# A two-layer transformer trunk on one core: state-space preparation moved from its own stage into the attention stage, DF scaling and y's gate into the scan loop, y's last norm into the merge stage

### Which function is being tuned?

```python
# DF branch
df_out = rmsnorm(df_o, df_subln) * (1.0 - lam_init)
# state-space branch: x, B, C through a depthwise convolution of 3 taps, then silu
xbc = silu(depthwise_conv(concatenate([s_x, s_b, s_c]), ssm_conv_w, ssm_conv_b))
xs, bm, cm = split(xbc)
dt = softplus(s_dt + ssm_dt_bias)          # 4 heads, 2 directions
A = -exp(ssm_a_log)
y_f, h_f = ssd_chunked(xs, dt[fwd], A[0], bm, cm, h0[fwd])
y_b, h_b = ssd_chunked(rev(xs), rev(dt[bwd]), A[1], rev(bm), rev(cm), h0[bwd])
y = y_f + rev(y_b) + ssm_d * xs
ssm_out = rmsnorm(y * silu(s_z), ssm_norm)
# merge
gates = sigmoid(gate_logits)               # 4 branches x 1024
out = sum_n(gates[n] * (br[n] @ w_branch[n])) @ w_out
```

### What does the change do?

The convolution, its silu, silu(z) and dt (softplus and the product with A) are computed by VectorE and ScalarE between the pairs of the attention stage, in place in `sx` and `sz` and in a part of `h`; the convolution is cut into 8 pieces, one every third pair. The silu uses tanh of half the argument, with the half taken into the taps. In the state-space stage one gate half instead of three stands ahead of the loop (`EARLY`), so two more stand in or behind it. The two DF reciprocals and scalings stand behind steps 2 and 4 of the loop. y's D term is fused into the first addition of each tile, and the gate with silu(z) is applied tile by tile. The norm of y is computed in the merge stage, with its sums of squares laid out as 4 quarters of 160 tokens over the partitions. The splits of the last two branch chunks come after it.

```diff
 
-    return t * P if t < NT - 1 else SAMPLE + 2
+    return SX_S + t * P if t < NT - 1 else SX_P
+
+
+class StepParts:
+
+
+    def __init__(self, g):
+        a, b = g["h"][:, 6, SAMPLE:T], g["h"][:, 7, SAMPLE:T]
+
+        def tiles(x):
+            return x.rearrange("p (a b) -> p a b", a=NT)
+
+        self.u, self.n, self.l = (tiles(a[:, 40 * i:40 * i + 40]) for i in range(3))
+        self.dt, self.a8 = (tiles(b[:, 40 * i:40 * i + 40]) for i in range(2))
+        self.ea, self.taps = b[:, 80:88], b[:, 88:104]
 
 
...
+            def prepare(i):
+
+                if i >= 2 and i % 3 == 2 and (i - 2) // 3 < len(pieces):
+                    n = (i - 2) // 3
+                    act.wait_ge(conv_arg, n + 1)
+                    act.activation(tanh_[:, 0:pieces[n][2]], arg[:, 0:pieces[n][2]], ACT.Tanh).then_inc(conv_tanh, 1)
+                if Z_FIRST <= i < Z_FIRST + 2 * len(z_pieces) and (i - Z_FIRST) % 2 == 0:
+                    n = (i - Z_FIRST) // 2
+                    a, z = z_pieces[n]
+                    act.wait_ge(sx_ready, len(pieces))
+                    if n:
+                        act.wait_ge(sz_ready, n)
+                    act.activation(z_part[:, :, 0:z - a], sz[:, :, a:z], ACT.Tanh, scale=0.5).then_inc(z_tanh, 1)
+                if i == DT_FIRST + 1:
+                    act.activation(sp_.ea, vec[:, V_ALOG:V_ALOG + 8], ACT.Exp)
+                    act.wait_ge(dt_arg, 1)
+                    act.activation(sp_.n, sp_.n, ACT.Exp).then_inc(dt_exp, 1)
+                if i == DT_FIRST + 3:
+                    act.wait_ge(dt_one, 1)
+                    act.activation(sp_.l, sp_.n, ACT.Ln).then_inc(dt_ln, 1)
+
...
+
+            def prepare(i):
+
+                if i >= 1 and i % 3 == 1 and (i - 1) // 3 < len(pieces):
+                    n = (i - 1) // 3
+                    c, first, w = pieces[n]
+                    if n == 0:
+                        chain.link(v, v.tensor_scalar(sp_.taps, vec[:, V_CW:V_CW + 16], 0.5, None, ALU.mult))
+                    else:
+                        v.wait_ge(sx_ready, n)
+                    tap = [sp_.taps[:, 4 * j + c:4 * j + c + 1] for j in range(4)]
+                    near = [sx[:, c, first - 1 + j:first - 1 + j + w] for j in range(3)]
+                    chain.link(v, v.tensor_scalar(arg[:, 0:w], near[0], tap[0], tap[3], ALU.mult, ALU.add))
+                    chain.link(v, v.scalar_tensor_tensor(out=arg[:, 0:w], in0=near[1], scalar=tap[1], in1=arg[:, 0:w], op0=ALU.mult, op1=ALU.add))
+                    v.scalar_tensor_tensor(out=arg[:, 0:w], in0=near[2], scalar=tap[2], in1=arg[:, 0:w],
+                                           op0=ALU.mult, op1=ALU.add).then_inc(conv_arg, 1)
+                if i >= 3 and i % 3 == 0 and (i - 3) // 3 < len(pieces):
+                    n = (i - 3) // 3
+                    c, first, w = pieces[n]
+                    v.wait_ge(conv_tanh, n + 1)
+                    v.scalar_tensor_tensor(out=sx[:, c, first:first + w], in0=tanh_[:, 0:w], scalar=1.0, in1=arg[:, 0:w],
+                                           op0=ALU.add, op1=ALU.mult).then_inc(sx_ready, 1)
+                if Z_FIRST < i <= Z_FIRST + 2 * len(z_pieces) and (i - Z_FIRST) % 2 == 1:
+                    n = (i - Z_FIRST) // 2
+                    a, z = z_pieces[n]
+                    v.wait_ge(z_tanh, n + 1)
+                    v.scalar_tensor_tensor(out=sz[:, :, a:z], in0=z_part[:, :, 0:z - a], scalar=1.0, in1=sz[:, :, a:z],
+                                           op0=ALU.add, op1=ALU.mult).then_inc(sz_ready, 1)
+                if i == DT_FIRST:
+                    chain.link(v, v.tensor_tensor(sp_.u, g["dtr"][:], vec[:, V_DTB:V_DTB + 8].unsqueeze(1).broadcast_to([P, NT, 8]), ALU.add))
+                    chain.link(v, v.tensor_scalar(sp_.n, sp_.u, -1.0, None, ALU.mult))
+                    v.tensor_tensor(sp_.n, sp_.u, sp_.n, ALU.min).then_inc(dt_arg, 1)
+                if i == DT_FIRST + 2:
+                    v.wait_ge(dt_exp, 1)
+                    v.tensor_scalar(sp_.n, sp_.n, 1.0, None, ALU.add).then_inc(dt_one, 1)
+                if i == DT_FIRST + 4:
+                    v.wait_ge(dt_ln, 1)
+                    chain.link(v, v.scalar_tensor_tensor(out=sp_.dt, in0=sp_.u, scalar=0.0, in1=sp_.l, op0=ALU.max, op1=ALU.add))
+                    chain.mark(v.scalar_tensor_tensor(out=sp_.a8, in0=sp_.dt, scalar=-1.0, in1=sp_.ea.unsqueeze(1).broadcast_to([P, NT, 8]),
+                                                      op0=ALU.mult, op1=ALU.mult))
 
...
-        EARLY = 3
+        EARLY = 1
...
-            act.activation(ea[:], vec[:, V_ALOG:V_ALOG + 8], ACT.Exp)
-            act.wait_ge(dt_arg, 1)
-            act.activation(dte[:], dtn[:], ACT.Exp).then_inc(dt_exp, 1)
-            act.activation(thz, sz[:], ACT.Tanh, scale=0.5).then_inc(z_tanh, 1)
-            gates.split_hi(act, 0)
-            gates.split_hi(act, 1)
             act.activation(dsq, df, ACT.Square).then_inc(df_sq_ready, 1)
-            act.wait_ge(df_ms_ready, 1)
-            act.activation(drstd, drstd, ACT.Sqrt).then_inc(df_root_ready, 1)
-            act.wait_ge(conv_ready, 1)
-            act.activation(th[:], xc[:], ACT.Tanh, scale=0.5).then_inc(conv_tanh, 1)
-            gates.tanh(act, 0)
-            gates.split_hi(act, 2)
-            gates.tanh(act, 1)
-            gates.split_hi(act, 3)
-            act.wait_ge(dt_one, 1)
-            act.activation(dtl[:], dte[:], ACT.Ln).then_inc(dt_ln, 1)
             for t in range(NT):
                 act.wait_ge(tok_turned, t + 1)
                 act.activation(xtok[:, t, :], ps[:, tok_bank(t), 0:384], ACT.Copy).then_inc(tok_copied, 1)
...
                     if j + 2 < NG:
                         gates.split_hi(act, j + 2)
 
-            act.wait_ge(a_ready, 1)
             repeat(0)
-            gates.tanh(act, 2)
-            gates.split_hi(act, 4)
+            gates.split_hi(act, 0)
+            gates.split_hi(act, 1)
+            act.wait_ge(df_ms_ready, 1)
+            act.activation(drstd, drstd, ACT.Sqrt).then_inc(df_root_ready, 1)
+            gates.tanh(act, 0)
+            gates.split_hi(act, 2)
             for s in range(NS):
                 if s + 1 < NS:
                     repeat(s + 1)
...
-            act.wait_ge(gated_ready, 1)
-            act.activation(ysq, y, ACT.Square).then_inc(ysq_ready, 1)
-            act.wait_ge(yms_ready, 1)
-            act.activation(yroot, yms, ACT.Sqrt).then_inc(yroot_ready, 1)
...
         def _(pe):
-            gates.half(pe, 0)
-            pe.wait_ge(df_sq_ready, 1)
-            for c in range(2):
-                pe.matmul(ps[:, 4 + 2 * c, :], cst[:, C_BLK:C_BLK + P], dsq[:, c, 0:SAMPLE], start=True, stop=True)
...
                 last.then_inc(bc_done, 1)
-            pe.wait_ge(tok_copied, NT)
+                if t == 1:
+
+                    pe.wait_ge(df_sq_ready, 1)
+                    pe.wait_ge(tok_copied, NT)
+                    pe.wait_ge(cum_read, 1)
+                    for c in range(2):
+                        pe.matmul(ps[:, c, :], cst[:, C_BLK:C_BLK + P], dsq[:, c, 0:SAMPLE], start=True, stop=True)
+                        last = pe.matmul(df_prompt(c), cst[:, C_BLK:C_BLK + P], dsq[:, c, SAMPLE:T], start=True, stop=True)
+                    last.then_inc(df_sums_done, 1)
+            gates.half(pe, 0)
             pe.wait_ge(bc_read, NT)
 
...
                     gates.half(pe, j)
-            pe.wait_ge(ysq_ready, 1)
-            for a, z, bank in ((0, SAMPLE, 2), (SAMPLE, T, 3)):
-                for c in range(2):
-                    last = pe.matmul(ps[:, bank, 0:z - a], cst[:, C_ONE:C_ONE + P], ysq[:, c, a:z], start=(c == 0), stop=(c == 1))
...
             link = lambda ins: chain.link(v, ins)
 
-            link(v.tensor_tensor(dtu[:], g["dtr"][:], vec[:, V_DTB:V_DTB + 8].unsqueeze(1).broadcast_to([P, NT, 8]), ALU.add))
-            link(v.tensor_scalar(dtn[:], dtu[:], -1.0, None, ALU.mult))
-            v.tensor_tensor(dtn[:], dtu[:], dtn[:], ALU.min).then_inc(dt_arg, 1)
-            for c in range(4):
-                if c in (1, 2):
-                    gates.split_lo(v, c - 1)
...
                 link(v.reciprocal(drstd[:, c], drstd[:, c]))
                 chain.mark(v.scalar_tensor_tensor(out=df[:, c], in0=df[:, c], scalar=sub[:, 0:1], in1=drstd[:, c],
                                                   op0=ALU.mult, op1=ALU.mult))
 
-            v.wait_ge(df_root_ready, 1)
+            chain.mark(v.memset(state[:, 1], 0.0))
             link(v.tensor_scalar(sub[:], vec[:, V_SUB:V_SUB + 1], vec[:, V_LI + 1:V_LI + 2], None, ALU.mult))
-            scale_df(0)
-            v.wait_ge(conv_tanh, 1)
-
-            link(v.tensor_scalar(th[:], th[:], 0.5, 0.5, ALU.mult, ALU.add))
-            v.tensor_tensor(xc[:], xc[:], th[:], ALU.mult).then_inc(conv_silu, 1)
-            gates.split_lo(v, 2)
-            gates.split_lo(v, 3)
-            v.wait_ge(dt_ln, 1)
```

(171 more changed lines are left out.)

3 lines of the change are left out of this document (1 added, 2 removed).

### What does the profiler show before the change?

One profiled execution on the slowest core, in us unless ns is written; L12 is line 12 of the kernel. 1 busy time (PEld: TensorE's weight loads), 2 busy tenths in 40 slices (PEclk: granted clock), 3 DMA queues, 4 the chain that ended last, 5 costly groups with the idle time before them and its releaser, 6 DMA issues. The chain is left out here.

```text
span 3106.0 us, 45614 instructions
## 1 busy us (share of the span) xinstructions
PE 2746.8 (88%) x17980; PEld 2172.5 (70%) x17980; DVE 1996.1 (64%) x2657; ACT 1430.2 (46%) x1654; POOL 384.7 (12%) x148
## 2 busy tenths in 40 slices
PE   4998999797886999999769899997988689999994
PEld 4996778696774666666469777876878456666663
DVE  3216556666637988998542274666565579988994
ACT  2113444332214777777331144443321167777772
POOL 0000000010000333333000000000100004333310
PEclk8999999898997999999889999998989789999997
DMA  7212222136846999999432111222295689999992
GB/s 254 74 37 81 58 59 68 43 93 225 334 150 250 377 390 383 392 385 387 174 126 80 54 52 52 67 59 64 67 353 197 233 286 385 387 390 387 388 388 79
DMA packets 378682, 645.02 MB, mean 208 GB/s; under 512 B 13072, under 2 KB 124816, under 8 KB 377616
## 3 DMA queue, kind: packets, MB, share of 16 engines
q1 hardware_dynamic: 372368, 621.71, 55.1%
q0 software_dynamic: 6144, 20.98, 2.9%
HBM read 591.13 MB, written 51.51 MB: 207 GB/s over the span
## 5 line engine op out<-in xcount | busy, mean ns | idle before, releaser
L2131 DVE TENSOR_TENSOR w_lo<-expert_raw,w_hi 128x2048 fp32r<-128x2048 f32 x384 | 868.0, 2287 | 89.3 <-ACT w_hi L2081 88.9
L2081 ACT ACTIVATE w_hi<-expert_raw 128x2048 fp32r<-128x2048 f32 x384 | 736.6, 1920 | 335.7 <-PE ps L2037 276.8
L2035 PE MATMUL ps<-w_hi,xe_hi 128*80 128x512 f32 x1024 | 407.5, 398 | 11.1 <-DVE xe_lo L2136 11.1
L2036 PE MATMUL ps<-w_lo,xe_hi 128*80 128x512 f32 x1024 | 404.2, 395 | 0.0
L2037 PE MATMUL ps<-w_hi,xe_lo 128*80 128x512 f32 x1024 | 400.2, 391 | 0.0
L2003 POOL DMA_INDIRECT h<-tok_rows,rows x32 | 267.1, 8347 | 288.4 <-DMA sum_rows<-h,rows 181.8
L554 PE MATMUL ps<-h_hi,in_w_hi 128*128 128x320 f32 x640 | 199.5, 312 | 27.1 <-DVE h_lo L606 27.1
L2035 PEld LDWEIGHTS ps<-w_hi,xe_hi 128*80 128x80 f32 x1024 | 152.2, 149 | 92.1 <-DVE xe_lo L2136 11.6
L1620 PE MATMUL ps<-branch_mix_hi,merge_w_hi 128*128 128x320 f32 x512 | 166.7, 326 | 52.1 <-DVE merge_w_lo L1699 45.6
L2037 PEld LDWEIGHTS ps<-w_hi,xe_lo 128*80 128x80 f32 x1024 | 152.2, 149 | 86.0 <-issue 1.2
L848 PE MATMUL ps<-h_hi,attention_gate_w_hi 128*128 128x320 f32 x640 | 206.4, 322 | 6.8 <-DVE attention_gate_w_lo L835 6.8
(11 more groups left out here) (303 smaller groups left out, 5436.4 us busy)
## 6 DMA issues: line engine op xcount, KB each, us to landing
expert_raw<-in_exp_w_gate SPq DMA_DIRECT2D x64, 2048.0 KB, 11.0
expert_raw<-in_exp_w_up SPq DMA_DIRECT2D x64, 2048.0 KB, 10.4
expert_raw<-in_exp_w_down SPq DMA_DIRECT2D x64, 2048.0 KB, 11.3
mod_raw<-in_mod_w SPq DMA_DIRECT2D x20, 2048.0 KB, 12.0
in_raw<-in_w_mix SPq DMA_DIRECT2D x20, 1024.0 KB, 5.4
attention_gate_raw<-in_w_in SPq DMA_DIRECT2D x80, 256.0 KB, 3.4
gate_tanh_back<-gate_rows SPq DMA_DIRECT2D x64, 320.0 KB, 8.0
gate_rows<-cq SPq DMA_DIRECT2D x40, 320.0 KB, 2.3
```

What stands on the lines that cost most here:

```text
L2035: pe.matmul(ps[0:SLOTS, bank, :], hi[:, k, :], whi[:, s, w, :], start=(k == 0), stop=False)
L2036: pe.matmul(ps[0:SLOTS, bank, :], hi[:, k, :], wlo[:, s, w, :], start=False, stop=False)
L2081: act.activation(whi[:, (2 * i + kh) % SPLIT], raw[:, i % RAW, KH * kh:KH * kh + KH], ACT.Copy).then_inc(hi_ready, 1)
L2131: v.tensor_tensor(wlo[:, s], raw[:, i % RAW, KH * kh:KH * kh + KH], whi[:, s].bitcast(F32), ALU.subtract).then_inc(lo_ready, 1)
```

### How long did it take before?

| | us |
|---|---|
| median of 3 runs | 3109.41 |
| lowest, highest | 3106.23, 3112.61 |
| span of the profiled execution | 3106.0 |
| TensorE busy in it | 2746.8 (88%) |
| VectorE busy | 1996.1 (64%) |
| ScalarE busy | 1430.2 (46%) |
| GpSimd busy | 384.7 (12%) |

### Did it help?

Faster: a run takes 1.7% less time than it did.

The kernel after takes 3054.91 us (median; 3049.13 to 3058.63) against 3109.65 for the kernel before in the same comparison: a ratio of 0.9828, 95% interval 0.9816 to 0.9839, or 54.7 us less. The profiled execution has a span of 3051.6 us. Busy times hardly differ from before (TensorE 2734.7 us, 90%; VectorE 1984.4 us, 65%; ScalarE 1429.7 us, 47%): the work is nearly the same, and time in which TensorE stood idle or ran at its lower clock went.

A forecast was written before the change was run, and what follows sets the result against it. TensorE was taken as the limit in attention and the scan loop, but waiting in the state-space stage's head and tail. The terms summed to about -29 us per layer, -58 for both, giving 3052 us, between 3034 and 3078.

The forecast's parts named there:

- Head: Start of the state-space stage, ahead of the first scan step: 14 to 18 us instead of 46, about -30 per layer.
- Two gate halves behind the loop: Two gate halves move into or behind the scan loop, TensorE's; about 3.9 us each, so +8 per layer.
- Tail: End of the state-space stage: of 15.1 us only a short gate and the barrier's 1 to 2 us stay, -13 per layer.
- Merge: Merge stage: the norm's chain on quarter-sized tiles sits between early chunks, partly hidden by DMA, +2 per layer.
- Attention: Attention stage: some 18 us of VectorE work enters idle stretches; single pairs delayed, one more ScalarE table load, +3 per layer.
- DF scaling in the loop: Scan loop: the two DF reciprocals go to a VectorE with 34 us to spare, costing perhaps 1 to 2 us.
- The feared outcome: Attention's 40 pair chains stall and the merge waits for the norm: +60 against -58, about 3116 us; chance of slower 0.03.

### Why the total was foreseen and one of its terms was not

The change made the kernel 54.7 us faster (3054.91 against 3109.65 us, ratio 0.9828, interval 0.9816 to 0.9839), because it takes away time in which TensorE, the engine that sets the time of attention and scan, stood idle or ran at the lower clock at both ends of the state-space stage. Two moves make the gain: the preparation into the attention stage (30.0 us) and y's norm into the merge stage (29.4 us). The third move, DF scaling, D term and tile gates into the scan loop, gained nothing (with y's norm in the merge, the kernel took 3080.5 us without it and 3084.9 with it), because the DF scaling stands there in two long blocks. 3052 us had been forecast, from a sum of -29 us per layer; the trace has -24.6 in the first layer and -28.7 in the second.

- **Head, -30 foreseen: the step held.** It was argued that only sums, transposes, masks and one gate half would stay ahead of the first scan step, 14 to 18 us instead of 46. The trace has 18.7 us in the first layer, a little above that, and 16.0 in the second, so -27.2 and -30.1. TensorE's waits of 6.9, 6.7 and 5.3 us there, for ScalarE and VectorE, which did the preparation between the operations it needed, are gone; the longest left is 1.5. With the preparation put back in the stage (y's norm in the merge, DF scaling, D term and tile gates in the loop all kept) the kernel took 3084.9 us, so moving it is worth 30.0 us. With three gate halves left ahead of the loop instead of one it took 3053.5 us, the same as with one: the gain is the preparation's and not the halves'.
- **Two gate halves behind the loop, +8 foreseen: the step held.** The end of the loop is 7.5 us longer in both layers. A half is 24 matmuls of 320 columns, which start 0.15 us apart wherever TensorE has no gap, so 3.6 us.
- **Tail, -13 foreseen: the step held.** From the last state update to the merge's first copy it is 3.2 instead of 16.3 us. With y's norm alone moved to the merge the kernel took 3080.5 us, 29.4 less than before, ratio 0.9903 (0.9883 to 0.9924); the stretches of its trace account for about 26 to 27 of these.
- **Merge, +2 foreseen: too high.** It changed by +0.9 and -0.1 us. DMA is at 1.02 to 1.03 of its share over the whole stage before and after, which fits a stage that DMA sets, in which 3 us more of VectorE and a norm's chain between early chunks find room.
- **Attention, +3 foreseen: too high.** 16.7 us of VectorE and 6.3 us of ScalarE work went in, with two more table loads of 1.28 us on ScalarE where one had been foreseen, and the stage is 292.1 instead of 291.9 us. TensorE has one new wait there, of 0.3 us. The pieces are short (the longest VectorE operation of the convolution takes 0.75 us, that of silu(z) 1.22), TensorE has a gate half of about 3.6 us behind every pair, and VectorE was idle for 115 us of 292. That it is the shortness of the pieces which makes them free in this stage was not tested here.
- **DF scaling in the loop, +1 to 2 foreseen: this step failed.** It was argued that VectorE had 34 us to spare in the loop and would take the two reciprocals nearly free. The ten steps became 7.1 us longer in the first layer and 7.0 in the second. Spare time on average was the wrong measure: one reciprocal of 128x640 takes 4.15 us and its scaling 0.89, in one block ahead of the split of the next gate weights, and TensorE waits 2.34 us for that split, twice per layer; its matmuls are slower after the waits, which makes up the other 2.4 us. With the same DF work cut into ten pieces of 128 tokens, one per step, the kernel took 3035.9 us (ratio 0.9762, 0.9744 to 0.9779), 19 us less than the change as it is, though VectorE was busier in the loop; with the DF work left out it took 3036.3 us. So the block's length was the cause, and all of its cost. About 15 us of the 19 are seen in the ten steps of the two layers and 1.3 at the end of the loops; the rest is spread over stretches by about 1 us each. With the two blocks back in the head the kernel took 3056.3 us: the first layer's head grew by 9.4 us and its ten steps shrank by 9.6.

The +5 to 6 us per layer that were missed in the loop were nearly offset by 3 us too many for attention and 1 to 2 too many for the merge. The closeness of the total owes something to that luck. The feared outcome was that attention's pairs and the merge would wait for the added work and lose some 60 us; neither stage shows a trace of it. The 3116 us given for it do not follow from its own terms, as +60 against -58 on 3109.4 us is about 3111.

On the clock: in the head and tail of before the granted clock was 0.75 and 0.55, and in the shortened head 0.82 in the first layer and 1.00 in the second. The same 90 matmuls kept TensorE busy for 16.25 us in the first and 13.14 us in the second, and that is the difference between the two heads. Why the clock fell in only one of two equal heads is open. The two levels show as a distance between starts of 0.27 and 0.15 us for 320 columns. The Trainium skill, page "TensorE: Matmul & The Clock Gate", in Part 1 on the clock gate, says that the array runs at 1.2 or 2.4 GHz and that activity is what releases the throttle; 320 columns at these two rates would be 0.267 and 0.133 us, as estimates from that page. The trace agrees at the lower level (0.27) and is 0.01 to 0.02 us above the estimate at the higher one (0.15).

### What carries over to other kernels?

Work off the critical engine can be moved into a stage bound by another one almost free, if it is cut so that each piece is short against the work that the critical engine has queued: the DF scaling cost 7 us per layer in the loop as two blocks of 5 us and nothing measurable as ten pieces of 1.3 us. In attention, 16.7 us of VectorE work in operations of at most 1.22 us cost 0.2 us. When pricing such a move, look not for the idle share of the engine but for the first operation behind the inserted block that the critical engine waits for, and how far ahead it is made. And a wait of TensorE can cost more than its own length: 4.7 us of waits cost 7.1 here.

### What was not expected of the hardware?

- A wait of only 2.34 us, in a loop where TensorE was otherwise busy, was followed by matmuls at the lower clock (320 columns 0.27 us apart from 621.7 to 625.1 us, granted clock 0.50).
- VectorE's reciprocal costs five times an addition of the same size: 4.15 us for 128x640 against 0.82 for the sum of two such tiles in the merge; it goes with the columns (0.95 us for 128x128, 1.14 for 128x160), so laying 640 tokens out as four quarters over the partitions took y's reciprocal from 4.16 to 1.14 us.
